# Grouped attention on one core: squares of a short tile one step later, q split behind the join, division ahead of the norm, q load between the stores

**Profile.** One profiled execution on the slowest core, in us unless ns is written; L12 is line 12 of the kernel. 1 busy time (PEld: TensorE's weight loads), 2 busy tenths in 40 slices (PEclk: granted clock), 3 DMA queues, 4 the chain that ended last, 5 costly groups with the idle time before them and its releaser, 6 DMA issues. The chain is left out here.

```text
span 1783.0 us, 24639 instructions
## 1 busy us (share of the span) xinstructions
PE 1580.2 (89%) x7910; PEld 1253.0 (70%) x7910; DVE 1127.4 (63%) x1773; ACT 902.9 (51%) x1354; POOL 290.6 (16%) x348
## 2 busy tenths in 40 slices
PE   9969999997999897989499953999999999999964
PEld 1117888876899786868378842788888888888731
DVE  2223344433566586858434346889898989989737
ACT  2111222215566585757412211778878787878721
POOL 0000111112111133344100001101011110100043
PEclk9988999997999898989799965999999999999977
DMA  9961122219711211111432454699999999999765
GB/s 375 394 252 43 69 80 83 71 55 324 204 35 29 64 37 48 37 54 55 140 130 106 142 196 158 219 405 408 398 407 406 404 402 407 402 407 404 261 215 221
DMA packets 154638, 381.03 MB, mean 214 GB/s; under 512 B 34460, under 2 KB 61340, under 8 KB 154564
## 3 DMA queue, kind: packets, MB, share of 16 engines
q1 hardware_dynamic: 141860, 335.88, 51.1%
q0 software_dynamic: 8096, 27.42, 4.1%
q10 hardware_dynamic: 4608, 16.78, 2.3%
HBM read 320.80 MB, written 59.24 MB: 213 GB/s over the span
## 5 line engine op out<-in xcount | busy, mean ns | idle before, releaser
L1972 DVE TENSOR_TENSOR exp_w_lo<-ring_raw,exp_w_hi 128x1024 fp32r<-128x1024 f32 x376 | 438.2, 1221 | 46.6 <-ACT exp_w_hi L1916 42.3
L1916 ACT CAST exp_w_hi<-ring_raw 128x1024 fp32r<-128x1024 f32 x376 | 368.1, 1051 | 52.5 <-PEq L93 30.4
L530 PE MATMUL prj_pp<-in_w_hi,prj_hT_hi 128*128 128x512 f32 (+1 forms) x400 | 149.0, 373 | 2.4 <-DVE prj_hT_lo L444 2.4
L530 PE MATMUL prj_pp<-in_w_lo,prj_hT_hi 128*128 128x512 f32 (+1 forms) x400 | 148.0, 370 | 0.0
L530 PE MATMUL prj_pp<-in_w_hi,prj_hT_lo 128*128 128x512 f32 (+1 forms) x400 | 147.8, 370 | 0.0
L1156 DVE CUSTOM_DVE_ANT_0 gqa_s<-gqa_sc,gqa_zero 128x1024 f32<-128x1024 f32 (+1 forms) x80 | 83.9, 1060 | 51.5 <-PE gqa_sc L1263 44.1
L252 PE MATMUL mod_pm<-mod_ring,mod_cT 128*2 128x512 f32 x256 | 112.8, 603 | 0.3 <-DVE mod_cT L211 0.3
L790 DVE CUSTOM_DVE_ANT_0 dil_s<-dil_sc,dil_counts 128x256 f32<-128x256 f32 x144 | 55.4, 423 | 84.7 <-PE dil_sc L870 78.0
L1886 POOL COPY exp_rows<-route_tokens 128x1 int32 (+1 forms) x32 | 35.7, 1116 | 440.4 <-PE exp_txp L2023 440.4
L2039 PE MATMUL exp_pa<-exp_w_hi,exp_xT_hi 128*128 128x512 f32 x256 | 105.2, 411 | 2.4 <-DVE exp_xT_lo L1976 2.4
L2039 PE MATMUL exp_pb<-exp_w_hi,exp_xT_hi 128*128 128x512 f32 x256 | 102.4, 400 | 3.8 <-DVE exp_w_lo L1972 3.8
(11 more groups left out here) (317 smaller groups left out, 3516.3 us busy)
## 6 DMA issues: line engine op xcount, KB each, us to landing
ring_raw<-in_w SPq DMA_DIRECT2D x376, 512.0 KB, 6.1
mod_ring<-in_w_ada SPq DMA_DIRECT2D x48, 512.0 KB, 6.0
y<-exp_y ACTq DMA_DIRECT2D x32, 512.0 KB, 6.9
y<-dil_zeros SPq DMA_DIRECT2D x1, 9728.0 KB, 32.0
mod_wraw<-in_w_in SPq DMA_DIRECT2D x16, 576.0 KB, 6.7
mod_ring<-in_w_adaf SPq DMA_DIRECT2D x16, 512.0 KB, 6.4
prj_x<-in_x_all SPq DMA_DIRECT2D x10, 512.0 KB, 3.6
q<-prj_stage SPq DMA_DIRECT2D x20, 256.0 KB, 2.0
```

The costliest lines, as they stand in the source:

```text
L530: mm = pe.matmul(pp[n][:, 0:hi - lo], a[:, b, k, :], w[:, k, lo:hi], start=(k == 0 and w is w_hi and a is hT_hi), stop=(k == KC - 1 and a ...
L1916: act.copy(w_hi[:, to, :], src).then_inc(hi_done, 1)
L1972: dve.tensor_tensor(w_lo[:, to, :], raw_at(e, c)[0], w_hi[:, to, :].bitcast(F32), ALU.subtract).then_inc(lo_done, 1)
```

**Starting point.**

| what | value |
|---|---|
| median of 3 runs | 1779.39 us (1774.79 to 1779.6) |
| profiled execution, its own time | 1785.28 us |
| its span | 1783.0 us |
| mean granted TensorE clock | 0.929 |
| TensorE busy | 1580.2 us, 89% of the span |
| VectorE, ScalarE, GpSimd busy | 1127.4, 902.9, 290.6 us |
| GpSimd's joins waiting for the weights, 595 to 875 us | 33.8 us in 8 waits |
| maxima (L1156) waiting for scores (L1263), same stretch | 44.1 us in 32 waits |
| squares (L1219) waiting for the division (L1057), same stretch | 11.3 us in 7 waits |
| transposes (L1279) waiting for the low part (L1166), same stretch | 11.3 us in 9 waits |
| squares, division, scaling by the norm, mean of one | 0.69, 1.05, 1.57 us |
| load of the far branch (L1005), median from issue to landing | 3.6 us |

**Computes.**

```python
qb = axial_rope(rmsnorm(qb.reshape(B, S, N_HEADS_B, HEAD_DIM), qn_g), cos_r, sin_r, cos_c, sin_c)
...
def block(qblk):                                   # 128 queries, 8 heads, 2 key/value heads
    s = jnp.einsum('bqkgd,bskd->bkgqs', qblk, k, preferred_element_type=F32) * scale
    p = jax.nn.softmax(s, axis=-1).astype(v.dtype)
    return jnp.einsum('bkgqs,bskd->bqkgd', p, v, preferred_element_type=F32).astype(q.dtype)
...
o = jnp.concatenate([rmsnorm(o_a, on_a_g), rmsnorm(o_b, on_b_g)], axis=-1)
x = x + g1 * jnp.dot(o, w_out)
```

**Change tried.** The squares of a short tile's first half (`squares(t, 0)`) are taken one step later, in the first step of the next tile. GpSimd splits the q of the tile behind a short one right behind the join of the tile ahead of it, and divides ahead of scaling the previous tile's second half. SyncE loads q of t + 3 between the two stores of t; before, it loaded q of t + 2 at the head of the turn, behind both stores of t - 1.

```diff
@@ stage_grouped, sync
             load_q(1)
             load_branches(0)
+            load_q(2)
             for t in range(NT):
-                if t + 2 < NT:
-                    sp.wait_ge(q_lo, max(t, 1))
-                    load_q(t + 2)
                 if t + 1 < NT:
                     if t >= 1:
                         sp.wait_ge(merged, t)
                     load_branches(t + 1)
                 sp.wait_ge(normed, 2 * t + 1)
                 sp.dma_start(o_dram[..., 0:WA], o[:, t % 2, 0, :]).then_inc(joined[t % 2], 16)
+                if t + 3 < NT:
+                    sp.wait_ge(q_lo, t + 1)
+                    load_q(t + 3)
                 sp.wait_ge(normed, 2 * t + 2)
                 sp.dma_start(o_dram[..., WA:2 * WA], o[:, t % 2, 1, :]).then_inc(stored[t % 2], 16)
@@ stage_grouped, gpsimd
                 if MAIN[t]:
                     join(t)
+                if t + 2 < NT and not MAIN[t + 1]:
+                    split_q(t + 2)
+                divide(t)
                 if t:
                     norm_o(t - 1, 1)
-                divide(t)
-                if t + 2 < NT and not MAIN[t + 1]:
-                    split_q(t + 2)
                 norm_o(t, 0)
@@ stage_grouped, vector
                 if hh is None and u % 2:
                     sums(u // 2)
-                    squares(u // 2, 0)
+                if hh == 0 and u and not MAIN[UNITS[u - 1][0]]:
+                    squares(u // 2 - 1, 0)
```

**Outcome.** Run time went down by 1.2%.

The kernel after took 1756.58 us (median of 6 runs, 1753.6 to 1760.55), the one before 1778.01 us (median of 6, 1774.79 to 1782.3): a ratio of 0.988, 95% interval 0.9862 to 0.9899, or 21.4 us less. That is faster by more than 0.3% and lies inside the range that was forecast.

A forecast was written before the change was run, and what follows sets the result against it. TensorE was taken to bound long tiles, and to stop twice at each short tile; 8.9 + 3.4 + 8.5 + 2 - 4 + 1 gave about 20 us, taken as 18: 1761 us, range 1754 to 1770.

The forecast's parts named there:

- the sum of about 20 us: Whole grouped attention: 8.9 + 3.4 + 8.5 + 2 - 4 + 1 us saved, taken as 18 us.
- The q transposes: TensorE's first stop at each short tile: idle 5.02 and 3.9 us goes, 8.9 us, plus 3.4 us of slow clock.
- Squares and division: TensorE's second stop at each short tile: moving squares and division saves 8.5 us idle and about 2 us slow clock.
- Given back: Behind both short tiles VectorE arrives some 3.5 us earlier and waits 1.5 to 2 us for the far load: minus 4 us.
- Long tiles: Division ahead of the norm removes VectorE waits near 0.8 us, mostly hidden behind TensorE: 1 us.
- The stages behind start earlier by as much: Stages after the grouped attention: they start earlier by as much as it gains.
- The feared loss: At the experts: weights stream at their loads' own rate, gain waited away, time stays 1778 us; chance within 0.3% 0.07.
- A discount of 2 us: Whole forecast: about 20 us taken as 18, as estimates of unbroken flow run high.

**Why the prediction was right in its time, and which of its terms were off.**

The time came out as forecast (1756.6 us; forecast 1761 us, range 1754 to 1770), and the sum of about 20 us stands against 21.4 us by the medians and 21.9 us in the stage. "In the stage" means here how much earlier TensorE starts the transposes near the end of the grouped attention than in the kernel before. The two short tiles are the tiles of 128 queries of the short request. Three terms came out too small, by 1.7, 2.0 and 0.4 us, and the loss that was set against them also came out too small, by 1.9 us. That they nearly cancel was luck.

**The main cause is the q of the tile behind each short tile.** GpSimd split it behind the division and SyncE loaded it behind both stores of the tile before, so TensorE stood 5.02 us at the first short tile and 3.9 us at the second, for a transpose whose input could have been ready earlier: in the kernel after it is ready 11 and 13 us ahead. With the earlier load and split alone the kernel took 1764.9 us against 1779.4 us, 14.5 us less of the 21.4 us; in that trace the stage ends 17.0 us earlier. The load alone, with the split left behind the division, took 1770.8 us, 8.6 us less.

- *The q transposes: 8.9 us of idle time and 3.4 us of slow clock, 12.3 us.* The idle time was right. The slow clock was mis-sized: in the kernel after the two q transposes are worth 7.3 and 6.7 us, 14.0 us together, so 5.1 us came on top of the idle time; where the load and split of q were moved alone they are worth 15.5 us. The prediction had TensorE's work stretched by 1.7 us behind each stop. In the 6 us behind the first stop the granted clock was 0.54 before and 1.00 after, and behind the second it was 0.50 from 765 to 771 us before; on top of the idle time the two places came to 2.3 and 2.8 us. A matmul of 512 columns took 0.63 us in them and 0.39 us elsewhere. The section "The HAM clock gate" of the Trainium skill's page "TensorE: Matmul & The Clock Gate" has the clock gated by how busy TensorE has lately been, at half or at full rate. The trace agrees: in the kernel before the first 3 us behind each of these stops have 0.50, and the windows from 697 and from 774 us on have 1.00.
- *Squares and division: 8.5 us of idle time and 2 us of slow clock.* Right in sum: behind the squares the kernel after gained 5.4 and 5.5 us. The cause was not told apart, though. With the squares put back to their old step, and the division still ahead of the norm, the kernel took 1758.6 us, the same within the interval, and VectorE waited 1.2 us there where it had waited 3.2 us. In the stage that kernel is 23.2 us ahead of the kernel before, where the moved q alone gives 17.0 us. So the division ahead of the norm brings the gain that stays. Moving the squares saves some 2 us more at each short tile, and the wait for the far branch, next in line, takes them back.
- *Given back: 4 us, by the far branch.* This is one of the two partial results of the dilated attention that are joined; SyncE loads it behind a store that the change does not move. The mechanism was right, as forecast: VectorE arrives before the far branch and waits, 2.42 us at the first short tile and 2.04 us at the second (forecast 1.5 to 2). The term was mis-sized. Behind these waits TensorE stopped 2.00 and 1.61 us, and after the first it came back at 0.63 us a matmul; 3.8 and 2.1 us were lost, 5.9 us. With the branches loaded one store earlier the wait vanished, only 0.6 and 0.4 us were lost there, and the kernel took 1749.5 us. So the wait itself cost 4.9 us. In the stage that kernel was 6.5 us ahead of the kernel after; 1.4 us of them lie elsewhere, at the q transpose of the second short tile, and their cause is open.
- *Long tiles: 1 us, "mostly hidden behind TensorE".* This step failed. VectorE's 0.8 us wait for the division was not hidden: each of four long tiles came 0.7 to 0.8 us sooner, 3.0 us in all. In these tiles VectorE waited for scores at most steps, from which the prediction read that TensorE alone set the pace. But ahead of the next transposes TensorE in turn idled 0.53 us for the low part, and that idle time is the evidence that counts. The first fence has the timeline of the kernel before at such a tile, with VectorE's wait; the second has that of the kernel after, where the same transposes start without the stop.

```profile
661.45 0.69 DVE L1219 CUSTOM_DVE_ANT_0 gqa_osq<-gqa_o 128x512 f32<-128x512 f32 x1 [0.83 <-POOL gqa_o L1057]
...
663.20 0.39 PE L1263 MATMUL gqa_sc<-kv_kL,kv_qT 128*128 128x512 f32 x1
...
664.11 1.05 PE L1279 MATMUL gqa_tp<-kv_ident_f,gqa_prob 128*128 128x128 f32 x7 [0.53 <-DVE gqa_p_lo L1166]
```

```profile
663.23 0.39 PE L1265 MATMUL gqa_sc<-kv_kL,kv_qT 128*128 128x512 f32 x1
663.46 1.03 PE L1281 MATMUL gqa_tp<-kv_ident_f,gqa_prob 128*128 128x128 f32 x8
```

- *The stages behind start earlier by as much.* Right: the output projection started 22.7 us earlier and the experts 21.2 us. The feared loss, that the stream of expert weights waits the gain away, did not come.
- *A discount of 2 us, since estimates of unbroken flow run high.* It took the sum away from the measured 21.4 us.

The terms as measured in the kernel after are 14.0 (q), 10.9 less 5.9 (division and squares, less the far branch) and 3.0 us (long tiles), which is 22.0 us; the trace has 21.9 us.

The parts do not simply add. Division and squares alone took 1776.3 us, only 3.1 us less than before. With q still loaded ahead of the branches VectorE waited 3.8 us for the far branch at each short tile, and the gain there was given back whole at the first and nearly whole at the second. The q load between the stores takes that load out of the branches' way, so it also serves the other part; by the ends of the stage the two parts alone give 17.0 + 3.6 = 20.6 us, and together 21.9 us.

**What to carry to other kernels.**

Where one engine's queue holds both urgent and patient work in program order, look at what stands ahead of each item that the busiest engine waits for: here a q split behind a division, and a load behind two stores. Before counting a removed wait as won, find the next transfer whose issue time does not move with it; the engine now arrives there early, and here that wait cost 4.9 us until its load was moved too. And read idle time on the busiest engine itself, also when the others mostly wait for it, as two engines can stop each other in turn.

**What the runs showed of the hardware.**

A stop of TensorE cost more than its length: 8.9 us of idle time at two stops were worth 14.0 us in the kernel after and 15.5 us where the load and split of q were moved alone. But the length of one stop does not say whether the slow clock follows. In the kernel after, a stop of 2.00 us was followed by matmuls of 0.63 us (granted clock 0.64 from 709 to 712 us). With the squares put back, a stop of 2.23 us was followed by matmuls of 0.40 us, and by a granted clock of 1.00 in every window around it. At the start of the second short tile the traces of all seven kernels have the same stop of 1.38 us, some us ahead of the q transpose. In the 3 us behind it the granted clock was 0.59 to 0.69 in five of them, the kernels before and after among the five, and 1.00 in two: with the load and split of q moved alone, and with the branches loaded earlier. So a forecast can take the cost of the slow clock from the rows of the kernel at hand, but only to within some us a stop, and two single traces can differ by 1 to 2 us from this alone. That is an estimate: the q transpose at this tile was worth 6.7 us in the kernel after, and 8.2 and 8.1 us in the two traces without the slow stretch.
